# Causal and window-edge masks of the prompt attention: added by VectorE in PSUM instead of by bf16 products on TensorE

### What is the reference?

```python
# selected branch ("L" below): causal
ms = spos[:, :, None] <= qpos[None, None, None, :, None]
ss = jnp.einsum('bqghd,bgqsd->bghqs', q, ksel).astype(jnp.float32) * scale
psel = jax.nn.softmax(jnp.where(ms, ss, NEG), axis=-1)
# window branch ("W" below): the last 512 keys
dpos = qpos[:, None] - wpos[None, :]
mw = (dpos >= 0) & (dpos < WINDOW) & (wpos[None, :] >= 0)
sw = jnp.einsum('bqghd,bsgd->bghqs', q, kw).astype(jnp.float32) * scale
pw = jax.nn.softmax(jnp.where(mw, sw, NEG), axis=-1)
```

### What was edited?

The two bf16 masks become one f32 tile `edges` (window edge, diagonal). TensorE no longer forms their products for L and W units; the score products end their accumulation themselves, and in wide units head 0 is announced right behind its own last product. VectorE adds the masks to the scores in PSUM ahead of the maximum: a narrow unit has one add of 2 x 128 columns, a wide L unit one of 128 columns for each head, a wide W unit one of 2 x 128 for each head. `link` makes the maximum wait for the add. The mask of C units stays on TensorE.

```diff
-        identb, causb, winb = sb("ident_b", [P, P], BF16), sb("causal_b", [P, P], BF16), sb("winlow_b", [P, P], BF16)
+        identb, edges = sb("ident_b", [P, P], BF16), sb("edge_masks", [P, 2, P])
...
                     if not wide(x):
                         for gg in range(G):
-                            part(gg, 0, n)
+                            mm = part(gg, 0, n, stop=True)
+                    else:
                         for gg in range(G):
-                            mm = mask(t[:, 512 * gg + n - P:512 * gg + n], causb[:])
-                    else:
-                        low = kind == "W"
+                            part(gg, 0, 512, stop=True)
                         for gg in range(G):
-                            part(gg, 0, 512, stop=not low)
-                        for gg in range(G):
-                            part(gg, 512, n)
-                        for gg in range(G):
-                            if low:
-                                mask(sc[gg][:, 0:P], winb[:])
-                            mm = mask(sc[gg][:, n - P:n], causb[:])
+                            mm = part(gg, 512, n, stop=True)
                             if gg == 0:
                                 mm.then_inc(s_sc, 1)
                 mm.then_inc(s_sc, 1)
...
                 elif not wide(x):
-                    ins = red(nm[:, r, 0:2], t[:].rearrange("p (g n) -> p g n", g=G)[:, :, 0:width(kind, qt)])
+                    n = width(kind, qt)
+                    t3 = t[:].rearrange("p (g n) -> p g n", g=G)
+                    own = t3[:, :, n - P:n]
+                    link(nc.vector.tensor_tensor(own, own, edges[:, 1:2, :].broadcast_to([P, G, P]), ALU.add))
+                    ins = red(nm[:, r, 0:2], t3[:, :, 0:n])
                 else:
-                    red(nm[:, r, 0:1], sc[0][:, 0:width(kind, qt)]).then_inc(s_nm, 1)
+                    n = width(kind, qt)
+
+                    def masked(g):
+                        if kind == "W":
+                            ends = sc[g][:, 0:5 * P].rearrange("p (a n) -> p a n", n=P)[:, 0::4]
+                            link(nc.vector.tensor_tensor(ends, ends, edges[:], ALU.add))
+                        else:
+                            link(nc.vector.tensor_tensor(sc[g][:, n - P:n], sc[g][:, n - P:n], edges[:, 1, :], ALU.add))
+
+                    masked(0)
+                    red(nm[:, r, 0:1], sc[0][:, 0:n]).then_inc(s_nm, 1)
                     dve.wait_ge(s_sc, ex_by[x])
-                    ins = red(nm[:, r, 1:2], sc[1][:, 0:width(kind, qt)])
+                    masked(1)
+                    ins = red(nm[:, r, 1:2], sc[1][:, 0:n])
                 ins.then_inc(s_nm, 1)
...
-            nc.vector.tensor_copy(causb[:], B[:, at["causal"]])
-            nc.vector.tensor_copy(winb[:], B[:, at["winlow"]])
+            nc.vector.tensor_copy(edges[:, 0, :], B[:, at["winlow"]])
+            nc.vector.tensor_copy(edges[:, 1, :], B[:, at["causal"]])
```

### What does the profiler show before the change?

The page is one execution under the profiler, slowest core; times in us unless marked ns, Lnnn a source line. Parts: engine busy times, 40 slices in busy tenths (PEclk is TensorE's granted clock), DMA queues, the critical chain, the costliest instruction groups (busy, mean ns, idle before and its releaser), DMA issues.

```text
span 2704.1 us, 44711 instructions
## 1 busy us (share of the span) xinstructions
PE 2546.2 (94%) x18242; PEld 2125.5 (79%) x18242; DVE 904.6 (33%) x2482; ACT 647.4 (24%) x1645; POOL 489.7 (18%) x476
## 2 busy tenths in 40 slices
PE   7999979989988869989999999999999999999994
PEld 3555546446656645589999999999999999999994
DVE  1133143227656433424232222332323232232321
ACT  1211222227656413411111111111111111111111
POOL 0000032010000101312322231231313132221311
PEclk9999988989999879989999999999999999999997
DMA  5000066022000252486787788798899998999994
GB/s 203 13 24 22 14 165 125 3 89 97 1 1 1 94 165 86 143 311 231 251 268 257 271 276 281 273 306 298 291 315 306 333 314 310 334 304 325 315 331 148
DMA packets 284113, 533.64 MB, mean 197 GB/s; under 512 B 53330, under 2 KB 96690, under 8 KB 283698
## 3 DMA queue, kind: packets, MB, share of 16 engines
q1 hardware_dynamic: 235586, 474.35, 49.5%
q0 software_dynamic: 33504, 46.98, 8.2%
q10 hardware_dynamic: 14816, 9.41, 1.3%
HBM read 492.22 MB, written 42.96 MB: 198 GB/s over the span
## 4 chain that ended last, share of the span: by engine, by line
PE 60%; DMA 2%; DVE 0%; SPq 0%; POOL 0%; issue 0%; POOLq 0%; ACT 0%; DVEq 0%; ACTq 0%
PE eo L2201 36%; PE eo L2212 19%; PE eo L2078 4%; DMA cache_rows<-in_w_up 1%; PE erp L2114 1%; DMA w_up<-summed_rows 1%; PE etp L2100 0%; DMA summed_rows<-window_rows,row_index_cur 0%; SPq L2015 0%; POOL summed_rows L2031 0%; POOL x_rows L2025 0%; DMA slot_tokens_gates<-token_gate_s,dest_s 0%; DMA x_rows<-h_rows,row_index_cur 0%; PE rankp L2136 0%; PE rankp L2147 0%
## 5 line engine op out<-in xcount | busy, mean ns | idle before, releaser
L2201 PE MATMUL eo<-rg_oret,w_up 128*128 128x128 f32 (+19 forms) x4096 | 507.4, 286 | 4.7 <-DVE rg_oret L2488 4.7
L2201 PEld LDWEIGHTS eo<-rg_oret,w_up 128*128 128x128 f32 x4096 | 504.3, 191 | 5.0 <-DVE rg_oret L2488 5.0
L2212 PE MATMUL eo<-rg_oret,mixT 128*128 128x128 f32 (+19 forms) x4096 | 507.8, 286 | 0.0
L2201 PE MATMUL eo<-rg_oret,cache_rows 128*128 128x128 f32 (+19 forms) x4096 | 505.3, 285 | 0.2 <-DMA cache_rows<-in_w_up 0.2
L2212 PEld LDWEIGHTS eo<-rg_oret,mixT 128*128 128x128 f32 x4096 | 503.6, 191 | 1.1
L2201 PEld LDWEIGHTS eo<-rg_oret,cache_rows 128*128 128x128 f32 x4096 | 502.1, 191 | 0.4 <-DMA cache_rows<-in_w_up 0.4
L2031 POOL DMA_INDIRECT summed_rows<-window_rows,row_index_cur x153 | 241.1, 1576 | 1082.5 <-ACT window_rows L2288 1045.6
L2507 DVE TENSOR_SCALAR window_rows<-eo,b_up_cur 128x128 f32<-128x128 f32 (+19 forms) x256 | 93.6, 365 | 1005.6 <-PE eo L2201 1005.6
L358 PE MATMUL zp<-w_in,xnT 128*128 128x512 f32 (+2 forms) x800 | 305.9, 538 | 1.4 <-DVE xnT L576 1.4
L2299 ACT ACTIVATE window_rows<-window_rows 128x128 f32<-128x128 f32 (+19 forms) x256 | 82.4, 322 | 853.0 <-DVE window_rows L2507 853.0
L358 PEld LDWEIGHTS zp<-w_in,xnT 128*128 128x128 f32 x800 | 146.1, 193 | 139.5 <-issue 122.7
(11 more groups left out here) (458 smaller groups left out, 2035.0 us busy)
## 6 DMA issues: line engine op xcount, KB each, us to landing
w_up<-in_w_up SPq DMA_DIRECT2D x64, 2048.0 KB
cache_rows<-in_w_up SPq DMA_DIRECT2D x64, 2048.0 KB, 12.7
mixT<-in_w_down SPq DMA_DIRECT2D x64, 2048.0 KB, 12.4
w_in<-in_w_in SPq DMA_DIRECT2D x3, 2048.0 KB, 12.6
x<-in_x_prompt SPq DMA_DIRECT2D x8, 512.0 KB, 3.8
window_rows<-in_x_prompt SPq DMA_DIRECT2D x8, 512.0 KB, 3.6
summed_rows<-window_rows SPq DMA_DIRECT2D x8, 512.0 KB, 2.7
h_rows<-h SPq DMA_DIRECT2D x8, 512.0 KB, 3.6
```

Of the source, the lines that this page charges most:

```text
L2201: mm = nc.tensor.matmul(up[c % 2][:, h, :N], U[c // 4][:, h, kk, w0:w0 + P], hT[:, kk, :N], start=(kk == 0), stop=(kk == KC - 1))
L2212: mm = nc.tensor.matmul(dn[d % 2][:, :N], Dn[:, kk // 4, kk % 4, d * P:d * P + P], aT[:, kk, :N], start=(kk == 0), stop=(kk == KC - 1))
```

### How long did it take before?

| | |
|---|---|
| time, median of 3 (lowest to highest) | 2699.89 us (2697.0 to 2700.99) |
| the profiled execution: its time, its span | 2705.78 us, 2704.1 us |
| the attention stage in the trace | about 588 to 897 us |
| 588 to 704 us (mostly narrow units): busy PE, DVE, ACT of 116 us | 109.15, 84.47, 81.30 |
| 704 to 897 us (mostly wide units): busy PE, DVE, ACT of 193 us | 173.40, 121.08, 117.06 |
| granted clock of PE in 588 to 897 us | 0.96 |

### Did it help?

The kernel now needs 0.81% more time.

| | before | after |
|---|---|---|
| time, median of 4 (lowest to highest) | 2699.01 us (2697.0 to 2700.99) | 2720.18 us (2717.21 to 2726.22) |
| ratio, 95% interval | | 1.0081 [1.0062, 1.0100] |
| span of the profiled execution | 2704.1 us | 2724.5 us |

A forecast was written before the change was run, and what follows sets the result against it. Wide units were taken as bound by the loop of scores, maximum, two exponentials and next scores, or by TensorE's work where that ends last, as in narrow units. Sum: +5.5 + 4 - 1.5 = +8 us, 2708 us, range 2697 to 2718.

The forecast's parts named there:

- TensorE would gain little from losing 160 mask products: L and W units: TensorE loses only about 9 us of work, 0.1 or 0.2 us per wide unit, 3.5 narrow.
- The sizes of the adds: VectorE: 96 adds at 0.29 us for 128 columns and 0.42 for 256, 36 us in all.
- both adds of a wide unit count, the second too: Wide units: both adds lie in the score-buffer loop, the first delaying the first maximum, the second the second maximum.
- The wide L units of 768 columns or more: Each gets 0.6 us longer and gives back 0.1, about 0.45 net; 5.5 us over 12 units.
- the slack of W units: W units and four 640-column L units: some slack beside TensorE's work, so 0.2 us each, 4 us over 20.
- The narrow units: Alternating buffers: VectorE has 31 us to spare for 13 us of adds; 1.5 us of TensorE's 3.5 comes back.
- A lower clock as the main cause: Experiments' rival, not in the prediction: TensorE with less work gets less clock, most of the 21 us; no chance given.

### Why the time went up, and by more than twice what was forecast

The main cause is that VectorE's adds lie in the chain that sets the pace of the wide units, with no slack to hide in. With the adds put into the wide units alone the kernel took 2716.52 us against 2700.44, 16.1 us of the change's 21. The wide units are those of query tiles 4 to 7. There the score buffers of the two heads are both taken by one unit, so the next scores start only when maximum and exponential of both heads are through. In a W unit of query tile 4 the distance from scores to scores was 4.27 us before, 4.06 with no masks at all and 4.91 with both adds: 4.06 plus twice 0.42, each add in its full length. With the mask products kept and the adds made as well it was 5.16, again two full adds more than before.

Point by point:

- That TensorE would gain little from losing 160 mask products held. Without any mask on L and W units the kernel took 2693.70 us, 6.7 us less; the prediction had bounded it by 9 us (its own terms, 0.1 and 0.2 us in 16 units each and 3.5 us, make 8.3).
- The sizes of the adds held: 0.29 us for 128 columns and 0.42 for 256 were forecast, 0.294 and 0.43 measured, 36.7 us in all.
- That both adds of a wide unit count, the second too, held. With only head 0's add the W unit of tile 4 took 4.48 us, with only head 1's 4.69, with both 4.90. The second exponential waits 0.31 us for the second maximum in the kernel after.
- The wide L units of 768 columns or more were forecast 0.45 us longer each, and became 0.43 to 0.48 longer.
- The step that failed is the slack of W units (attention over the window) and of the L units (attention over all keys) of 640 columns. The prediction took a net 0.2 us each for 20 units, 4 us in all, because TensorE's transposes and value products seemed to last about as long as the loop. That they last about as long was right, but it leaves no slack. The two ended together: in a W unit of tile 4 before, the second exponential ended at 741.41 us and TensorE's last weight loads for the value products at 741.45. Nearly all of the added time showed: W units became 0.64 us longer in tiles 4 and 5, 0.49 in tile 6, 0.40 in tile 7, the short L units 0.42. By these steps, taken for all 20 units, they cost about 10.4 us instead of 4, an estimate. Slack is what one chain has left when the other is longer; with two of equal length there is none, and the products taken away shortened both. The W units of tiles 6 and 7 had some: from no masks to both adds they went from 4.28 to 4.95 and from 4.50 to 5.09 us, 0.67 and 0.59 for 0.85 us of adds.
- The narrow units were forecast to give back 1.5 us, because VectorE was idle for 31 us of their stretch. They cost 2.3 us instead: with the adds in narrow units alone the kernel took 2702.73 us, ratio 1.0012 [1.0003, 1.0022]. VectorE's idle time lies ahead of each maximum, while it waits for scores; the add comes behind those scores and delays all that follows. In the last units of tile 1 VectorE was idle for 0.34 us ahead of a maximum, less than the 0.43 us of an add; with the adds TensorE waited up to 0.30 us for the scaling there, and four units took 7.96 us instead of 7.52. In tile 3 the later maximum delayed the exponentials, and with them ScalarE's copy of transposed scores, which frees the buffer of the next transposes: these took 1.34 us instead of 1.04, and a W unit 3.35 instead of 3.18.
- Wide and narrow parts alone add up to 16.1 + 2.3 = 18.4 us, the change to 21.2. The intervals of the two parts (0.44 to 0.77% and 0.03 to 0.22%) add up to one that overlaps that of the whole (0.62 to 1.00%), so that no joint effect is shown. The trace of the kernel after has 6.9 us in query tile 1 at a granted clock of 0.57, nearly all at 1.2 GHz, behind a 1.4 us idle time of TensorE; tile 1 was 2.4 us longer there than with the narrow adds alone. In tile 7 one W unit behind a 1.6 us wait of TensorE took 6.08 us at a granted clock of 0.72, where another took 5.09 at 1.00. The trace of the kernel with the adds in wide units alone has the same (6.12 us at 0.72) and the one with products and adds two such units (6.42 and 6.26 at 0.73), while the traces before, with no masks, with one add of the two and with the narrow adds alone have no W unit over 4.7 us in this place. So about 1 us of the 16.1 may be clock as well, and it seems to come with the longer waits; one trace of each kernel doesn't prove it.
- A lower clock as the main cause is excluded. With the adds in the wide units alone the granted clock in 590 to 905 us was 0.96, as before, and the kernel was 16.1 us slower all the same. With the mask products kept and the adds made as well, the kernel took 2725.61 us, more than the changed kernel and not less; with neither, TensorE had the least work, the granted clock was 0.96 too, and the time was the lowest. In the trace of the kernel after it was 0.92, which goes with the stretch in tile 1 and others in tiles 4 and 7; besides the 1 us in tile 7 that may be a part of the 3 us left over, and no run here shows how much.

### What carries over to other kernels?

Work that moves from a busy engine to an idler one is priced by where it lands in the chain between two uses of the same buffer: here, in most of the wide units, each add cost its full 0.29 or 0.42 us, while the products that the adds replaced had cost 0.05 us each. When the busy engine and the loop end together, as here within 0.04 us, count no slack; test it with a run that leaves the work out on both engines, since the step without it plus the added work was the step measured (4.06 + 0.85 = 4.91 us). Idle time of an engine ahead of the data that it waits for can't take work that needs this data.

### What did the runs show of the hardware?

A mask product that follows other products of the same unit is cheap: four bf16 products of 128 columns lengthened a W unit's step by 0.21 us, and two of them cost nothing where VectorE was adding for the other head meanwhile (4.48 = 4.06 + 0.42). VectorE's add in place in PSUM took 0.294 us for 128 and 0.43 for 256 columns, the same with the mask in bf16 as in f32.
